# Routing inside the output projection: choosing experts block by block and a slot table with fixed rows per expert, in a hybrid layer with 32 experts

## The diff under test

- In the output projection VectorE now also chooses the experts of block t-2 during block t (`choose`), TensorE ranks them (`rank`), and VectorE computes their slots (`place`), so GpSimd scatters two columns of entries per block during the projection. The Fori loop of VectorE there is unrolled.
- The table has 2048 fixed rows for each expert instead of tiles packed one behind another, so a slot needs no totals. It is cleared by nine transfers at the start of the stage. The router's counts at the end give the list of tiles, spread to all partitions by a product with diagonal matrices.
- The router product swaps its operands: the router weights (32 columns) are stationary, in four column groups with a partial sum each, and a small product (`fold_logits`) adds the four and turns the result.
- The routing stage is gone. The expert stage has no scatters and no table in SBUF: each pair looks up its 128 entries in DRAM with an indirect transfer, and each tile its own 64 (`fetch`). The identity and the semaphore counts that let the weight loads start no longer wait for GpSimd.
- The token gather is issued one pair earlier: pair p+2 when pair p+1 has been transposed, ahead of the scatter-add of the tile.

```diff
 XP=64
-SLOT_ROWS=XP*128
-assert SLOT_ROWS>=TS*MT_ALL
+assert MT_ALL<=128 and TS==64
+TABLE_ROWS=9*64*128
+assert TABLE_ROWS>=(NE-1)*S+(128-2*S//TS)*TS+TS and TABLE_ROWS>=NE*S
 XROWS=S+TS
...
 
             step(0, 0, first=True)
-            with eng.Fori(0, TT//2-1) as g:
+            step(1, 1, second=True)
+            step(2, 0)
+            with eng.Fori(1, TT//2-1) as g:
                 step(g*2+1, 1)
                 step(g*2+2, 0)
             step(TT-1, 1, last=True)
+        RANK, TOTAL=320, 384
...
         @block.gpsimd
         def _(pool):
             identity_tile(nc, pool, ident, made)
             pool.memset(eps[:], EPS).then_inc(made, 1)
...
+            table=slot_table.rearrange("(a p i) o -> a p i o", p=128, i=64)
+            for a in range(TABLE_ROWS//(64*128)): pool.dma_start(table[a], spare[:]).then_inc(table_cleared, 16)
...
+            pool.wait_ge(table_cleared, TABLE_ROWS//(64*128)*16)
+            for t in range(TT):
+                pool.wait_ge(slotted, t+1)
+                for q in range(2): pool.indirect_dma_start(out=slot_table, out_offset=bass.IndirectOffsetOnAxis(
+                        ap=slots[:, q, t:t+1], axis=0), in_=entries[:, q, t], in_offset=None).then_inc(scattered, 16)
+            pool.wait_ge(scattered, 32*TT)
...
             def router(t):
                 pe.wait_ge(hT_copied, t*4+4+1)
                 pe.wait_ge(logits_copied, t+1)
+                if not (isinstance(t, int) and t==0): pe.wait_ge(slotted, t)
                 for k in range(KD):
-                    m=nc.tensor.matmul(ps[:, LB, 0:NE], hT[:, k], rw[:, k], start=(k==0), stop=(k==KD-1))
-                m.then_inc(logits_ready, 1)
-            def step(t, j, first=False, last=False):
+                    q=k%4
+                    m=nc.tensor.matmul(ps[q*NE:(q+1)*NE, LB, 0:128], rw[:, k], hT[:, k], start=(k<4),
+                            stop=(k>=KD-4))
+                m.then_inc(parts_ready, 1)
+            def fold_logits(t):
+                pe.wait_ge(parts_copied, t+1)
+                nc.tensor.matmul(ps[:, LB, 256:256+NE], parts[:], fold[:], start=True, stop=True).then_inc(
+                        logits_ready, 1)
+            def rank(t):
+                pe.wait_ge(chosen, t+2)
+                nc.tensor.matmul(ps[:, LB, RANK:RANK+NE], tri[:], M[:], start=True, stop=False)
+                nc.tensor.matmul(ps[:, LB, RANK:RANK+NE], ones[:], tally[:], start=False, stop=True).then_inc(
+                        ranked, 1)
+            def step(t, j, first=False, second=False, last=False):
                 y=lambda i: None if last else y_turn(t+1, 1-j, i)
                 h=lambda i: None if first else h_turn(t-1, 1-j, i)
                 pe.wait_ge(yT_copied, t*4+5)
@@ -1600,12 +1689,25 @@
                         y(3)
                         h(2)
                     if e==5: h(3)
-                    if e==6 and first: pe.wait_ge(rw_loaded, 16)
+                    if e==6 and first:
+                        pe.wait_ge(rw_loaded, 32)
+                        pe.wait_ge(fold_made, 5)
+                        pe.wait_ge(consts_made, 12)
+                    if e==2 and not first and not second: rank(t-2)
                     if e==6 and not first: router(t-1)
+                    if e==7 and not first: fold_logits(t-1)
             for i in range(4): y_turn(0, 0, i)
             paired(pe, step)
             for i in range(4): h_turn(TT-1, 1, i)
+            rank(TT-2)
             router(TT-1)
+            fold_logits(TT-1)
+            rank(TT-1)
+            pe.wait_ge(tallied, TT+1)
+            nc.tensor.matmul(ps[:, LB, TOTAL:TOTAL+NE], ones[:], tally[:], start=True, stop=True).then_inc(totaled, 1)
+            pe.wait_ge(diag_made, 3)
+            nc.tensor.matmul(ps[:, YB, 0:384], ones[:], yT[:, 0, 0:3].rearrange("p k n -> p (k n)"), start=True,
+                    stop=True).then_inc(spread, 1)
...
             def logits_copy(t):
+                act.wait_ge(parts_ready, t+1)
+                nc.scalar.copy(parts[:], ps[:, LB, 0:128]).then_inc(parts_copied, 1)
                 act.wait_ge(logits_ready, t+2)
-                nc.scalar.copy(logits[:, bass.ds(t, 1), :].rearrange("p o e -> p (o e)"),
-                        ps[:, LB, 0:NE]).then_inc(logits_copied, 1)
-            def step(t, j, first=False, last=False):
+                act.wait_ge(chosen, t+1)
+                nc.scalar.activation(aff[:], ps[:, LB, 256:256+NE], ACT.Exp, scale=-1.0).then_inc(logits_copied, 1)
...
+            dve.sem_inc(chosen, 1)
+            dve.sem_inc(tallied, 1)
+            def choose(t):
+
+                dve.wait_ge(logits_copied, t+2)
+                then(V.tensor_scalar(aff[:], aff[:], 1.0, None, ALU.add))
+                then(V.reciprocal(aff[:], aff[:]))
+                then(V.tensor_tensor(sel[:], aff[:], rb[:], ALU.add))
+                for q in range(2):
+                    then(V.tensor_reduce(m[:, q], v8(sel[:]), AX.X, ALU.max))
+                    then(V.tensor_tensor(v8(t8[:]), v8(sel[:]), up(m[:, q], EPG), ALU.is_equal))
+                    then(V.tensor_tensor(v8(t8[:]), v8(t8[:]), lead(ie[:], GRP), ALU.mult))
+                    then(V.tensor_reduce(i8[:], v8(t8[:]), AX.X, ALU.min))
+                    then(V.tensor_tensor(v8(oh[:, q]), lead(ie[:], GRP), up(i8[:], EPG), ALU.is_equal))
+                    if q==0: then(V.scalar_tensor_tensor(out=sel[:], in0=oh[:, 0], scalar=-BIG, in1=sel[:],
+                            op0=ALU.mult, op1=ALU.add))
+                then(V.tensor_tensor(gs[:], m[:, 0], m[:, 1], ALU.add))
+                then(V.tensor_reduce(gb[:, 0:1], gs[:], AX.X, ALU.max))
+                then(V.scalar_tensor_tensor(out=gs[:], in0=gs[:], scalar=gb[:, 0:1], in1=ig[:], op0=ALU.is_equal,
+                        op1=ALU.mult))
+                then(V.tensor_reduce(gb[:, 1:2], gs[:], AX.X, ALU.min))
+                then(V.tensor_scalar(goh[:], ig[:], gb[:, 1:2], None, ALU.is_equal))
+                for q in range(2):
+                    then(V.tensor_tensor(v8(oh[:, q]), v8(oh[:, q]), up(goh[:], EPG), ALU.mult))
+                    then(V.tensor_tensor(t8[:], oh[:, q], aff[:], ALU.mult))
+                    then(V.tensor_reduce(a12[:, q:q+1], t8[:], AX.X, ALU.add))
+                then(V.tensor_tensor(a12[:, 2:3], a12[:, 0:1], a12[:, 1:2], ALU.add))
+                then(V.reciprocal(a12[:, 2:3], a12[:, 2:3]))
+                then(V.tensor_scalar(entries[:, :, t, 1], a12[:, 0:2], a12[:, 2:3], None, ALU.mult))
+                V.tensor_tensor(M[:], oh[:, 0], oh[:, 1], ALU.add).then_inc(chosen, 1)
+                dve.wait_ge(chosen, t+2)
+            def place(t):
+
+                dve.wait_ge(ranked, t+1)
+                then(V.tensor_tensor(t8[:], first_row[:], ps[:, LB, RANK:RANK+NE], ALU.add))
+                for q in range(2):
+                    then(V.tensor_tensor(sel[:], oh[:, q], t8[:], ALU.mult))
+                    then(V.tensor_reduce(sf[:, q:q+1], sel[:], AX.X, ALU.add))
+                V.tensor_copy(slots[:, :, t], sf[:]).then_inc(slotted, 1)
+                V.tensor_tensor(tally[:], tally[:], M[:], ALU.add).then_inc(tallied, 1)
+                dve.wait_ge(slotted, t+1)
+                dve.wait_ge(tallied, t+2)
             def step(t, j):
+                if t>=2: choose(t-2)
                 dve.wait_ge(x_loaded[j], (t-j)*8+16)
                 for n in range(4):
                     c=slice(n*512, (n+1)*512)
@@ -1675,174 +1837,51 @@
                     nc.vector.tensor_tensor(gated[:, n%2], ps[:, n], g1[:, c], ALU.mult).then_inc(acc_used, 1)
                     dve.wait_ge(acc_used, t*4+(n+5))
                     nc.vector.tensor_tensor(xb[:, j, c], xb[:, j, c], gated[:, n%2], ALU.add).then_inc(x1_ready, 1)
+                    if n==1 and t>=2: place(t-2)
                 dve.wait_ge(rs_ready, t+1)
                 dve.wait_ge(x1_stored, t*16+16)
                 nc.vector.tensor_scalar(xb[:, j], xb[:, j], ss[:, j:j+1], None, ALU.mult).then_inc(xn_ready, 1)
-            with dve.Fori(0, TT//2) as g:
-                for j in range(2): step(g*2+j, j)
-            dve.wait_ge(logits_copied, TT+1)
...
+            for t in range(TT): step(t, t%2)
+            for t in (TT-2, TT-1):
+                choose(t)
+                place(t)
+
+
+            dve.wait_ge(totaled, 1)
+            total=ps[:, LB, TOTAL:TOTAL+NE]
+            cmp=gated[:].rearrange("p a (b i) -> p (a b) i", i=S//TS)
+            then(V.tensor_tensor(cmp, up(total, S//TS), lead(mi[:], NE), ALU.is_gt))
+            then(V.tensor_reduce(nt[:], cmp, AX.X, ALU.add))
+            then(V.tensor_tensor_scan(end[:], ones[:, 0:NE], nt[:], 0.0, ALU.mult, ALU.add))
+            then(V.tensor_scalar(t8[:], end[:], pidx[:], None, ALU.is_le))
+            then(V.tensor_reduce(vals[:, 3:4], t8[:], AX.X, ALU.add))
+            then(V.tensor_tensor(sel[:], t8[:], nt[:], ALU.mult))
+            then(V.tensor_reduce(vals[:, 4:5], sel[:], AX.X, ALU.add))
```

(147 more changed lines are left out.)

230 lines of the change are left out of this document (53 added, 177 removed).

## What the kernel has to compute

```python
D_MODEL = 2048; SEQ = 2048; N_EXPERTS = 32   # 4 groups x 8 experts
TOP_K_EXPERTS = 2; D_FF_EXPERT = 512
...
y = jnp.concatenate([att, hm], axis=-1) @ w_out[l]
x = x + g1 * y
h2 = rmsnorm(x, ffn_norm_g[l]) * (1 + sc2) + sh2
x = x + g2 * grouped_moe(h2, router_w, router_b, w_gate_up, w_down)
...
def grouped_moe(h, router_w, router_b, w_gate_up, w_down):
    aff = jax.nn.sigmoid((xt @ router_w).astype(jnp.float32))
    sel = aff + router_b.astype(jnp.float32)
    grp = sel.reshape(T, N_EXPERT_GROUPS, EXPERTS_PER_GROUP)
    grp_score = lax.top_k(grp, TOP_K_EXPERTS)[0].sum(-1)
    g_idx = jnp.argmax(grp_score, axis=-1)
    in_grp = jnp.take_along_axis(grp, g_idx[:, None, None], axis=1)[:, 0]
    _, loc = lax.top_k(in_grp, TOP_K_EXPERTS)
    e_idx = g_idx[:, None] * EXPERTS_PER_GROUP + loc
    a = jnp.take_along_axis(aff, e_idx, axis=1)
    gates = a / a.sum(-1, keepdims=True)
    ...
    gu = lax.ragged_dot(xs, w_gate_up, group_sizes)
    gt, up = jnp.split(gu, 2, axis=-1)
    ys = lax.ragged_dot(jax.nn.silu(gt) * up, w_down, group_sizes) * gate_s[:, None].astype(xt.dtype)
    out = jnp.zeros_like(xt).at[tok_s].add(ys)
```

## The kernel as it stood

| | |
|---|---|
| median of 3 runs | 6619.02 us (6616.2 to 6629.25) |
| profiled execution | 6623.97 us, its span 6621.9 us |
| TensorE busy, whole span | 5992.2 us, 90% |
| VectorE busy, whole span | 2238.9 us, 34% |
| granted clock, whole span | 0.951 |
| output projection, stretch 3560 to 4440 us | TensorE busy 880.00 of 880.00, VectorE 96.94, ScalarE 150.26, clock 0.99 |
| routing, stretch 4440 to 4530 us | TensorE busy 28.71 of 90.00, VectorE 40.47, clock 0.62 |
| stretch 4530 to 4601 us | TensorE busy 0.08 of 71.00, GpSimd 38.45, clock 0.50 |
| experts, stretch 4601 to 6400 us | TensorE busy 1736.15 of 1799.00, clock 0.99, 257 GB/s |

### Its profile

One profiled execution on the slowest core, in us unless ns is written; L12 is line 12 of the kernel. 1 busy time (PEld: TensorE's weight loads), 2 busy tenths in 40 slices (PEclk: granted clock), 3 DMA queues, 4 the chain that ended last, 5 costly groups with the idle time before them and its releaser, 6 DMA issues. The chain is left out here.

```text
span 6621.9 us, 71759 instructions
## 1 busy us (share of the span) xinstructions
PE 5992.2 (90%) x23443; PEld 2962.1 (45%) x23443; DVE 2238.9 (34%) x5039; ACT 1186.4 (18%) x2702; POOL 1077.5 (16%) x1004
## 2 busy tenths in 40 slices
PE   7995999999999899999679999992999999999992
PEld 2553555555554466666554455441333333333331
DVE  0301666867787344434450110112111111111112
ACT  0402111111111133223441111110011011010102
POOL 0000000000000688898000000002101101010100
PEclk9996999999999999999789999995999999999996
DMA  6512333233322222222252111113867566787666
GB/s 249 176 58 82 123 115 122 85 122 107 115 93 95 99 87 87 85 88 80 94 199 108 63 76 63 63 57 112 309 219 264 188 221 242 287 314 281 241 241 260
DMA packets 310674, 988.43 MB, mean 149 GB/s; under 512 B 31016, under 2 KB 132686, under 8 KB 259422
## 3 DMA queue, kind: packets, MB, share of 16 engines
q1 hardware_dynamic: 267696, 822.78, 34.0%
q0 software_dynamic: 38512, 155.44, 8.3%
q10 hardware_dynamic: 4160, 6.91, 0.3%
HBM read 824.87 MB, written 160.19 MB: 149 GB/s over the span
## 5 line engine op out<-in xcount | busy, mean ns | idle before, releaser
L1010 PE MATMUL idx_ps<-idx_w_in_ring,idx_hT_tiles 128*128 128x440 f32 x3584 | 1347.2, 535 | 0.8 <-DMA idx_hT_tiles<-h_tiles 0.8
L2015 PE MATMUL ex_ps<-ex_w_gate_up,ex_xT 128*64 128x512 f32 x5248 | 1148.6, 595 | 17.9 <-DMA ex_w_gate_up<-in_w_gate_up_dram 15.7
L1010 PEld LDWEIGHTS idx_ps<-idx_w_in_ring,idx_hT_tiles 128*128 128x128 f32 x3584 | 674.5, 190 | 661.5 <-issue 659.4
L1589 PE MATMUL op_ps<-op_w_out,op_yT 128*128 128x512 f32 x2048 | 905.9, 598 | 9.4 <-issue 7.1
L2015 PEld LDWEIGHTS ex_ps<-ex_w_gate_up,ex_xT 128*64 128x64 f32 x5248 | 371.5, 137 | 736.1 <-issue 713.2
L1099 DVE TENSOR_SCALAR_CACHE_REDUCE idx_equal<-idx_isc,idx_threshold_bits 128x384 bf16<-128x384 f32 (+13 forms) x434 | 642.0, 1479 | 15.5
L1589 PEld LDWEIGHTS op_ps<-op_w_out,op_yT 128*128 128x128 f32 x2048 | 385.4, 192 | 461.3 <-issue 458.8
L2031 PE MATMUL ex_ps<-ex_w_down,ex_actT 128*64 128x512 f32 x2624 | 585.2, 599 | 3.2 <-issue 3.2
L2086 DVE TENSOR_TENSOR ex_gate_sig<-ex_ps,ex_sigmoid 128x256 f32<-128x256 f32 x82 | 34.8, 425 | 1091.0 <-ACT ex_sigmoid L2056 1091.0
L1231 POOL TENSOR_SCALAR att_ada_w_ring<-att_ada_w_ring,silu_c 128x512 f32<-128x512 f32 x256 | 397.5, 1561 | 36.6 <-DMA att_ada_w_ring<-in_ada_w_dram 32.3
L312 PE MATMUL in_acc<-in_w_in_ring,in_hT 128*128 128x420 f32 x1024 | 366.1, 519 | 3.0 <-DMA in_w_in_ring<-in_w_in_dram 3.0
(11 more groups left out here) (313 smaller groups left out, 5184.6 us busy)
## 6 DMA issues: line engine op xcount, KB each, us to landing
ex_w_gate_up<-in_w_gate_up_dram SPq DMA_DIRECT2D x256, 1024.0 KB, 15.1
ex_w_down<-in_w_down_dram SPq DMA_DIRECT2D x128, 1024.0 KB, 6.9
idx_hT_tiles<-h_tiles SPq DMA_DIRECT2D x114, 1024.0 KB, 5.3
att_ada_w_ring<-in_ada_w_dram POOLq DMA_DIRECT2D x128, 512.0 KB, 3.9
mod_ada_w_ring<-in_ada_w_dram SPq DMA_DIRECT2D x8, 4096.0 KB, 24.5
idx_w_in_ring<-in_w_in_dram SPq DMA_DIRECT2D x7, 3520.0 KB, 15.0
z<-idx_z_stage SPq DMA_DIRECT2D x112, 220.0 KB, 5.2
in_w_in_ring<-in_x_dram SPq DMA_DIRECT2D x16, 1024.0 KB, 7.9
```

The source lines that it names most:

```text
L1010: t=nc.tensor.matmul(ps[:, Z_BANK+j, 0:ZN2], hT[:, j, k], wz[:, cb%2, k], start=(k==0), stop=(k==KD-1))
L1589: m=nc.tensor.matmul(ps[:, n], yT[:, j, k], w[:, k, n*512:(n+1)*512], start=(k==0), stop=(k==KD-1))
L2015: m=nc.tensor.matmul(ps[g*64:(g+1)*64, GU].rearrange("p (u c) -> p u c", u=2), xT[:, j, k, h*64:(h+1)*64], w[:, :, g], start=(k==0), stop= ...
```

## On the chip

The kernel now needs 2.3% less time.

The kernel takes 6470.58 us (6461.51 to 6478.49), before 6623.82 us beside it; the ratio is 0.9769, 95% interval 0.9751 to 0.9787. The profiled execution has a span of 6468.5 us, 153.4 us less.

A forecast was written before the change was run, and what follows sets the result against it. It saw TensorE idle 122.8 us behind a serial routing chain, waiting for tokens in the experts, and full in the projection. Gap minus 85, tokens minus 40, router minus 13: minus 138, 6481 us, range 6440 to 6525.

The forecast's parts named there:

- The gap: Between last router product and first expert transpose: most of the serial chain moves under the projection, minus 85 us.
- The tokens: Expert stage: the other 44.9 us of token waits and some slow matmuls vanish, part returning as weight waits, minus 40 us.
- the reserve: Expert stage: weights have less time at each change of expert, so some token gain comes back as weight waits.
- a risk for the scatters: Part of the slower case: table lookups delay the scatters, helping eat the gain, 6650 us; slower 0.04.
- The router: Router product in projection: if 128-column weight loads bound 512 passes, 61.9 us becomes about 35 with 32 columns; minus 13 us.
- The other half of the step: Router term in the projection: fold and rank add about 12 us.
- The other side: Projection: per-block choosing holds VectorE past TensorE's demand, or rank products wait, some 10 us per block; 6650 us, slower 0.04.

## Looking back

### Why the prediction was right on the sum and wrong on the router

It said 6481 us, 138 less than before, in three terms: the gap between projection and experts 85, the waits for tokens 40, the router product 13. The time was 6470.58 us, 153.2 less than the kernel before beside it.

**The main cause.** Of the 153.4 us by which the profiled span fell, 90.2 lie between the last projection product and the first token transpose, where TensorE waits for one serial chain. The chain lost 42.3 us between the end of the tile list and the start of the table lookup (32 scatters of 1.26 us each), 27.3 us on VectorE (14 of 16 blocks are chosen and placed under the projection), 16.3 us of table read and gather, and 4.3 us ahead of them. That the scatters were on the path was shown directly: with the scatters alone put back behind the routing this gap grew by 37.9 us. The 27.3 us on VectorE are read from the two traces; no run put them back alone.

**The gap: right.** From the end of the last router product to the first transpose it was to shrink by 85 us; it went from 122.8 to 37.0, minus 85.8. The parts that were left were priced at 20 us for small VectorE operations, 1 for the stage's change, 5 for the lookup and 13 for the gather, and measured 21.0, 1.2, 5.9 and 8.8. (The priced parts add up to 39 us, which gives minus 84 and not 85.) The price of a small operation came from a row of 16 that took 3.51 us. That weights are now requested 2.5 us after the stage starts is not what closed the gap: moving their request ahead of the scatters in the kernel before changed the time by a factor of 0.9993 (0.998 to 1.0007).

**The tokens: right, but the reserve was explained in part only.** 44.9 us of waits were to vanish with some slow matmuls, and weight waits to take part of it: minus 40. The expert stretch fell by 35.3 us. The waits vanished, the token transposes took 10.5 us less (94.8 to 84.3), and weight waits rose by 21.8 us, from 15.7 to 37.5. The reason given, less time for the weights, covers 9.7 of these 21.8 us: with the gathers ahead alone in the kernel before, and no lookups in DRAM, the weight waits were 25.4 us and the stretch was 44.3 us shorter. The rest goes with the lookups, which the prediction had only as a risk for the scatters: with three more lookups for each tile, 246 in all, the stretch grew by 23.9 us. Whether they delay the weights in the DMA engines or by keeping GpSimd busy is not shown.

**The router: the step that failed.** It said that the 32 passes of a block's router product may be bound by loading 128 columns of weights, that all 512 passes would take about 35 us instead of 61.9 with 32 columns, that fold and rank add about 12, and that 13 us would be gained (its own numbers give 15). The 512 passes took 18.1 us, 3.4 times less and not 1.8; the projection gained 34.1 us, and the tail behind its last product 4.3 more. The step left out what the swap does to the moving side, which went from 32 to 128 columns. With the same narrow weights in a single column group the product of a block took 3.68 us, against 3.65 before: the width of the weights by itself gave nothing. The gain came with sending successive products to four column groups in turn, each with its own partial sum, which takes 1.08 us. The load records are shorter (median 110 ns for 32 columns against 192 for 128), but in one group the passes follow each other every 107 ns, a quarter of the 429 ns of a 512-column pass, so the 128 moving columns set the pace there (an estimate from these rows); in four groups in turn the loads follow every 25 ns, about a quarter of 107. That the router term had the right sign is in part luck: its mechanism, narrower loads, would have given no gain without the column groups.

The gain from the four groups agrees with the Trainium skill, "TensorEngine Tiling (Array Packing)", section "When to Use Tiling", which recommends for a moving side of 32 columns to swap the operands and use four column tiles. The Trainium skill's "TensorE: Matmul & The Clock Gate", section "LDWEIGHTS (loading the stationary operand)", has the load time go with the number of columns, by 1.2 columns a ns. The trace agrees with that slope for the products (110, 137 and 192 ns for 32, 64 and 128 columns, about 0.85 ns a column), on top of some 83 ns in every record; the loads for the token transposes, 128 columns in 140 ns, lie below it.

A second part of the projection's gain was in no term: the clock. Before, in five of 15 blocks the products behind the router's ran partly at the lower level, a granted clock of 0.50, and the block took 1.70 us more, 8.5 us in all; after, none did. With the old router product put back into the kernel after, eight of 15 did. In every case the fall came right behind a router product of 32 moving columns and 3.65 us; behind one of 128 moving columns (1.08 us, or 3.68 us in a single column group) it did not come. The other half of the step, 12 us for ranks and fold, was well sized: a block is 1.69 us shorter at full clock, while its router product takes 2.48 us less of TensorE, from its start to the start of the next product, and the 0.79 us between make 12 us in 15 blocks.

**The other side.** The strongest way to a slower kernel was VectorE holding TensorE in each block. It did not occur: the choosing of a block ends in time, and no wait of TensorE for VectorE stands inside the loop of the projection, only at its end (7.0 us for the last choice).

**What is open.** Going to four column groups also gives each group a partial sum of its own, where a single group adds 16 products into one; no run separated the two. No run had narrow weights and a narrow moving side together, which would show the pace of 32-column loads alone. The clock's fall was read from the traces and not tested by a run of its own.

### What to carry to other kernels

A stage that all later work waits for, with TensorE idle, is worth its full length once it is cut into blocks and done under a stage whose engines have room; price what stays behind the last block by small operations (0.2 us each here) and it can be forecast within a few us. For a product with 32 output columns, make the narrow side stationary and rotate it over the four column groups; the swap alone brings nothing, as it makes the other side the moving one. A wait that vanishes gives back in the next resource (here weight waits, 15.7 to 25.4 us), and every tiny table lookup beside the weight loads has a price, 0.1 us here, that its bytes do not show.

### What the runs showed of the hardware that was not expected

- f32 passes of the router product in the same column group followed each other at 107 to 115 ns, with 128 columns on one side and 32 on the other, whichever of the two was the weights; in four groups in turn at 25 to 34 ns.
- f32 passes of 512 moving columns took 429 ns in the whole array and 218 ns each when they went to two column groups of 64 in turn.
- Behind router products of 32 moving columns (3.65 us) the granted clock fell to 0.50 in five of 15 blocks in one kernel and in eight of 15 in another, 1.7 us each; behind those of 128 moving columns it never fell.
- 82 tile lookups and 41 pair lookups of at most 128 entries of 8 bytes cost the expert stage 9 to 12 us, most of it in waits for weights.
- With 12 MB of weights loading beside them, the median time from issue to landing of a scatter was 6.7 us, against 2.1 us in the same kernel without. In the table with fixed rows it was 4.6 us with few loads beside them.
